# Gated delta rule: convolutions that read PSUM, key sums off TensorE, and more projection tiles within the triangular inverse

## The edit

- The convolutions read the projection's PSUM bank; ScalarE's eviction applies the last tap in place of a plain copy. The buffer `raw` is gone.
- The column sums (squares by VectorE, then one-column matmuls) are gone. Key sums come from the diagonal of `kk` by VectorE, `key_sums`, at the head of each group. Queries are transposed by TensorE within the inverse and squared and summed by ScalarE.
- The blocks of the inverse's first level are moved by four small DMAs into a zeroed buffer, in place of GpSimd's masking multiply.
- VectorE splits the last slab of a group's projection; GpSimd split four.
- 13 units ("projection tiles" in the kernel's words) of the next group lie within the inverse, where four did, and 51 in the scan.
- The squares of the outputs spread over the scan; the last chunk's come after `silu(g, 7)`, ahead of the decays. Roots, means and scaling come before the block inversion.

```diff
+            def turn_queries(g, j):
+                pe.wait_ge(*taken(12 * g + 10 + j))
+                for t in range(NT):
+                    mm = pe.transpose(psum[2 + j][:, t * P:(t + 1) * P], q_of[g % 2][j][:, t * P:(t + 1) * P], ident)
+                mm.then_inc(q_turned, 1)
...
-            column_sums(0)
...
+                next_tiles = iter([(n, k) for n in range(8) for k in range(KD)])
+                def next_group(count):
+                    if ahead:
+                        for n, k in itertools.islice(next_tiles, count):
+                            if k == 0 and n in (2, 3):
+                                pe.wait_ge(q_summed, 8 * g + 4 * n - 4)
+                            project(n, (k,))
...
-                                pe.wait_ge(level_ready, 4 * g + h + 1)
+                                pe.wait_ge(level_in, 64 * (g + 1))
...
+                    factor(0, chunks)
+                    factor(1, chunks)
                     if lv < 2:
-                        for h in range(HG):
-                            factor(h, chunks)
-                        for h in range(HG):
-                            update(h, chunks)
-                            if ahead and lv == 0 and h == 0:
-                                project(0, range(0, 2))
...
+                        next_group(1)
+                        factor(2, chunks)
+                        factor(3, chunks)
+                        if lv == 1:
+                            next_group(1)
+                        update(0, chunks)
+                        update(1, chunks)
+                        if lv == 0:
+                            next_group(2)
+                        update(2, chunks)
+                        update(3, chunks)
+                        turn_queries(g, lv)
                     else:
-                        factor(0, chunks)
-                        factor(1, chunks)
+                        next_group(2)
...
+                    next_group(2)
...
                     if ahead:
-                        project(2 * c, range(0, 5) if c else range(4, 5))
+                        next_group(4 if c else 5)
...
-                        project(2 * c, range(5, KD))
-                        if c == NCH - 1:
-                            column_sums(g + 1)
-                        project(2 * c + 1, range(0, 3))
+                        next_group(4 if c else 5)
...
-                        project(2 * c + 1, range(3, KD))
+                        next_group(64 if c == NCH - 1 else 4)
...
+            def query_sums(g, j):
+                act.wait_ge(q_turned, 2 * g + j + 1)
+                for t in range(NT):
+                    rows = psum[2 + j][:, t * P:(t + 1) * P]
+                    act.activation(rows, rows, ACT.Square, accum_out=square_sums(g)[:, 4 * j + t:4 * j + t + 1]).then_inc(q_summed, 1)
...
                 silu(g, 7)
+                if g:
+                    out_squares(g - 1, v_of[(g + 1) % 2], (NT - 1,))
                 logs_and_exps()
                 act.wait_ge(key_cols, 3 * g + 1)
...
+            def key_sums(g):
+                if g:
+                    dve.wait_ge(blocks_moved, PER_GROUP * g)
+                for j in range(2):
+                    dve.wait_ge(kk_ready, 4 * g + j + 1)
+                    own.did(dve.tensor_tensor(R2(spare), R2(kk[:, j, :]), masks[:, 0:1, :].to_broadcast([P, NT, P]), ALU.mult))
+                    own.settle()
+                    ins = dve.tensor_reduce(square_sums(g)[:, 8 + 4 * j:12 + 4 * j], R2(spare), AX.X, ALU.add)
...
+                if g:
+                    scaled_outs(g - 1, v_of[(g + 1) % 2])
                 invert_blocks(g)
...
-                for h in range(HG):
-                    pool.wait_ge(a_ready, 4 * g + 4)
-                    pool.tensor_tensor(R2(level_A[h]), R2(A_T[:, h, :]),
-                                       masks[:, 7:8, :].to_broadcast([P, NT, P]), ALU.mult).then_inc(level_ready, 1)
                 pool.wait_ge(inverted, g + 1)
-                pool.wait_ge(vb_ready, 4 * g + 4)
-                if g:
-                    pool.wait_ge(ssq_ready, 4 * g)
                 split_lo(6 * g + 6)
                 split_lo(6 * g + 7)
                 if g + 1 < GROUPS:
-                    for n in range(8, 12):
-                        if n == 11:
-                            pool.wait_ge(conv_done, 8 * g + 16)
+                    for n in range(8, 11):
                         split_lo(6 * g + n)
```

More of the change, by code:

```diff
@@ L188, in build @@
         z_T, at = cut(at, HG, S)
-        raw, at = cut(at, 3, S)
+        level_A, at = cut(at, HG, S)
         k_rows, at = cut(at, 2, S)
@@ L192, in build @@
         kq, at = cut(at, 2, S)
-        spare, at = cut(at, 2, S)
+        spare, at = cut(at, S)
         A_T, at = cut(at, HG, S)
@@ L215, in build @@
         level_P = lambda h: squares[h]
-        level_A = [raw[:, 0, :], raw[:, 1, :], raw[:, 2, :], spare[:, 0, :]]
         z_of = lambda g, h: gate_out[:, 4 * g + h, :] if g < GROUPS - 1 else z_T[:, h, :]
-        blocks_in, blocks_out = [spare[:, 1, 256 * n:256 * n + 256] for n in range(2)]
+        blocks_in, blocks_out = [spare[:, 256 * n:256 * n + 256] for n in range(2)]
         block_rows = lambda v: v.rearrange("p (j i) -> p j i", j=BLK)
@@ L233, in build, with conv_of @@
         diagonal = A_T.rearrange("p h (t c) -> p (h t) c", t=NT), Y_T.rearrange("p h (t c) -> p (h t) c", t=NT)
+        below = level_A.rearrange("p h (t c) -> p (h t) c", t=NT)
+        def conv_of(g, n):
+            dst = (q_of[g % 2] + k_of[g % 2])[n] if n < 4 else v_of[g % 2][:, n - 4, :]
+            return dst, 2 * g + n if n < 2 else 8 + 2 * g + n - 2 if n < 4 else 16 + 4 * g + n - 4
         def block_view(tensor, b):
@@ L259, in build @@
         silu_done = sem("silu_done")
-        l2_sq = sem("l2_sq")
+        q_turned, q_summed = sem("q_turned"), sem("q_summed")
         l2_rms = sem("l2_rms")
-        sums_done, key_logs, key_cols, o_mean = sem("sums_done"), sem("key_logs"), sem("key_cols"), sem("o_mean")
+        key_logs, key_cols, o_mean = sem("key_logs"), sem("key_cols"), sem("o_mean")
         rows_hi, rows_ready = sem("rows_hi"), sem("rows_ready")
@@ L269, in build @@
         a_ready, blocks_moved, inverted, y_cleared = sem("a_ready"), sem("blocks_moved"), sem("inverted"), sem("y_cleared")
-        level_ready = sem("level_ready")
+        level_in = sem("level_in")
         xt_done, xt_ready = sem("xt_done"), sem("xt_ready")
@@ L342, in taken @@
         def taken(c):
+            if c < 12 * GROUPS and c % 12 < 8:
+                return conv_done, 8 * (c // 12) + c % 12 + 1
             if c in by_vector:
@@ L546, in move_blocks @@
                 sp.dma_start(blocks_in, blocks_d).then_inc(blocks_moved, 16)
+                sp.wait_ge(y_cleared, 1)
+                for b in range(0, P, 2 * BLK):
+                    r, c = slice(b, b + BLK), slice(b + BLK, b + 2 * BLK)
+                    sp.dma_start(below[r, :, c], diagonal[0][r, :, c]).then_inc(level_in, 16)
                 sp.wait_ge(inverted, g + 1)
@@ L549, in move_blocks @@
                 sp.wait_ge(blocks_moved, PER_GROUP * g + 160)
-                sp.wait_ge(y_cleared, g + 1)
+                sp.wait_ge(y_cleared, g + 2)
                 for b in rows_of_sync:
@@ L951, in _ @@
                 pe.wait_ge(silu_done, 8 * g + 4)
-                pe.wait_ge(rows_ready, 1)
-                for j in range(2):
-                    for n in range(2):
+                pe.wait_ge(rows_ready, 2)
+                for n in range(2):
+                    for j in range(2):
                         rhs = (k_T, q_T)[n]
@@ L963, in _ @@
                 for h in range(HG):
[L964 removed]
+                    pe.wait_ge(kk_ready, 4 * g + (1, 3, 2, 4)[h])
                     pe.matmul(R2(psum[4 + h][:, :]), ident_r, negmask_r.unsqueeze(1).to_broadcast([P, NT, P]), start=True, stop=False)
[L966 to L967 removed]
+                    mm = pe.matmul(psum[4 + h][:, :], pick[:, 4 * g + h:4 * g + h + 1].to_broadcast([P, P]), head_rows, start=False, stop=True)
                     mm.then_inc(gb_done, 1)
[L969 removed]
                 project(9, range(KD))
@@ L976, in _ @@
                 for h in turn_order:
+                    if h == turn_order[2]:
+                        project(10, range(0, 2))
                     if h % 2 == 0:
@@ L984, in _ @@
                     mm.then_inc(vt_done, 1)
-                project(10, range(KD))
+                project(10, range(2, KD))
                 project(11, range(KD))
@@ L1008, in factor @@
                             if lv == 0:
-                                pe.wait_ge(level_ready, 4 * g + h + 1)
-                        A, Y = level_A[h] if lv == 0 else A_T[:, h, :], turned_Y(g, h)
+                                pe.wait_ge(level_in, 64 * (g + 1))
+                        A, Y = level_A[:, h, :] if lv == 0 else A_T[:, h, :], turned_Y(g, h)
                         for t in ts:
@@ L1029, in _ @@
```

(117 more changed lines are left out.)

7 lines of the change are left out of this document (removed).

## The computation

```python
def gated_deltanet_mixer(h, w_in, conv_w, a_log, dt_bias, norm_w, w_out):
    proj = h @ w_in                                   # 512 x 1024 by 1024 x 6176
    qkv, z, b_logit, a_logit = jnp.split(proj, ...)
    qkv = jax.nn.silu(causal_depthwise_conv(qkv, conv_w))   # 4 taps
    q, k, v = jnp.split(qkv, [GDN_QK, 2 * GDN_QK], axis=-1)
    q, k = l2_normalize(q), l2_normalize(k)           # each serves two value heads
    beta, g = sigmoid(b_logit), -exp(a_log) * softplus(a_logit + dt_bias)
    o = chunked_gated_delta_rule(q, k, v, g, beta)
    return (rms_norm(o, norm_w) * silu(z)) @ w_out

def chunked_gated_delta_rule(q, k, v, g, beta):       # per head and chunk
    # decay = exp(G_i - G_j) for i >= j, G the running sum of g
    # (1 + strict_lower(beta k k^T * decay)) u = beta v: a triangular solve
    # then a scan over the chunks:
    #   v_new = u - w s;  o = q_dec s + (q k^T * decay) v_new
    #   s = s * state_decay + k_dec^T v_new
```

## Baseline

| | before |
|---|---|
| median of three runs | 1871.92 us (1871.51 to 1878.3) |
| profiled execution | 1876.45 us, its span 1874.7 us |
| PE busy | 1826.9 us, 97% |
| DVE busy | 1068.6 us, 57% |
| ACT busy | 709.6 us, 38% |
| POOL busy | 150.0 us, 8% |
| mean granted TensorE clock | 0.983 |

### One profiled run, no edit

How to read it: one execution, slowest core, us unless ns; L and a number is a source line. 1 busy time by engine, 2 the same in 40 slices (tenths; PEclk the granted TensorE clock), 3 DMA queues, 4 the chain that set the end, 5 groups by cost and what they waited for, 6 DMA issues and landing times.

```text
span 1874.7 us, 26769 instructions
## 1 busy us (share of the span) xinstructions
PE 1826.9 (97%) x10668; PEld 1470.0 (78%) x10668; DVE 1068.6 (57%) x1782; ACT 709.6 (38%) x1293; POOL 150.0 (8%) x65
## 2 busy tenths in 40 slices
PE   8999999999999999999999999889999999999998
PEld 5778778888887788888888787448876778888887
DVE  5558656686645744444453655752623487777434
ACT  5543544535445312112124623664413432222333
POOL 0033323233102000000000000000000000000000
PEclk9999999999999999999999999899999999999999
DMA  5412221122134332232233351003422323223321
GB/s 186 81 36 70 55 69 58 46 68 57 47 135 113 101 109 93 90 110 90 90 109 94 88 113 45 1 26 110 135 68 82 99 68 101 100 90 99 104 73 62
DMA packets 178833, 157.94 MB, mean 84 GB/s; under 512 B 32625, under 2 KB 175534, under 8 KB 178698
## 3 DMA queue, kind: packets, MB, share of 16 engines
q1 hardware_dynamic: 168320, 152.61, 26.4%
q0 software_dynamic: 1248, 3.19, 1.2%
q10 hardware_dynamic: 9163, 0.72, 0.4%
HBM read 152.77 MB, written 3.73 MB: 83 GB/s over the span
## 4 chain that ended last, share of the span: by engine, by line
PE 86%; DVE 8%; ACT 4%; issue 2%; DMA 1%; SPq 0%; DVEq 0%; ACTq 0%
PE bank L724 13%; PE bank L725 13%; PE bank L726 13%; PE bank L825 5%; PE bank L827 5%; PE bank L826 5%; PE bank L714 4%; PE bank L896 4%; PE bank L898 4%; PE bank L897 4%; DVE arena L2329 1%; PE bank L1003 1%; PE bank L1014 1%; PE bank L1025 1%; DVE arena L2291 1%
## 5 line engine op out<-in xcount | busy, mean ns | idle before, releaser
L1457 ACT ACTIVATE w_hi<-ring 128x2048 fp32r<-128x2048 f32 x122 | 233.5, 1914 | 545.2 <-PE bank L726 390.9
L724 PE MATMUL bank<-h_hi,w_hi 128*128 128x512 f32 x1056 | 413.0, 391 | 2.2 <-DVE w_lo L2045 2.0
L726 PE MATMUL bank<-h_hi,w_lo 128*128 128x512 f32 x1056 | 411.0, 389 | 0.0
L725 PE MATMUL bank<-h_lo,w_hi 128*128 128x512 f32 x1056 | 410.9, 389 | 0.0
L2045 DVE TENSOR_TENSOR w_lo<-ring,w_hi 128x2048 fp32r<-128x2048 f32 x99 | 226.6, 2289 | 254.8 <-ACT w_hi L1457 254.8
L724 PEld LDWEIGHTS bank<-h_hi,w_hi 128*128 128x128 f32 x1056 | 198.2, 188 | 47.3 <-issue 4.6
L726 PEld LDWEIGHTS bank<-h_hi,w_lo 128*128 128x128 f32 x1056 | 198.2, 188 | 41.4
L725 PEld LDWEIGHTS bank<-h_lo,w_hi 128*128 128x128 f32 x1056 | 198.3, 188 | 41.2 <-issue 0.5
L2755 POOL TENSOR_TENSOR w_lo<-ring,w_hi 128x2048 fp32r<-128x2048 f32 x23 | 105.5, 4587 | 1224.3 <-ACT w_hi L1457 1129.5
L825 PE MATMUL bank<-h_hi,w_hi 128*128 128x512 f32 x432 | 169.8, 393 | 1.6 <-DVE arena L2715 1.0
L827 PE MATMUL bank<-h_hi,w_lo 128*128 128x512 f32 x432 | 168.2, 389 | 0.0
(11 more groups left out here) (417 smaller groups left out, 2521.5 us busy)
## 6 DMA issues: line engine op xcount, KB each, us to landing
ring<-in_sc_w_in SPq DMA_DIRECT2D x32, 1024.0 KB, 5.4
ring<-in_gdn_w_in SPq DMA_DIRECT2D x24, 1024.0 KB, 5.4
ring<-in_w_up SPq DMA_DIRECT2D x22, 1024.0 KB, 5.1
ring<-in_gdn_w_out SPq DMA_DIRECT2D x8, 1024.0 KB, 5.0
ring<-in_sc_w_out SPq DMA_DIRECT2D x8, 1024.0 KB, 4.9
ring<-in_w_down SPq DMA_DIRECT2D x8, 1024.0 KB, 5.2
ring<-in_w_in SPq DMA_DIRECT2D x4, 1024.0 KB, 5.6
ring<-in_w_mk SPq DMA_DIRECT2D x4, 1024.0 KB, 5.3
```

Source lines behind the costliest of these rows:

```text
L724: pe.matmul(o, a_hi(k), b_hi(k), start=(k == tiles[0]), stop=False)
L725: pe.matmul(o, a_hi(k), b_lo(k), start=False, stop=False)
L726: mm = pe.matmul(o, a_lo(k), b_hi(k), start=False, stop=(k == tiles[-1]))
L1457: act.activation(w_hi[:, plan[n]["pair"], :], ring[:, n % 2, :], ACT.Copy).then_inc(w_hi_ready, 1)
```

## Expected

TensorE was taken to bound the kernel in the delta rule. Column sums net of query transposes 15 us, plus 7 us in the inverse, minus 2 us for fresh waits, made 20 us less: 1852 us, range 1842 to 1864.

## Measured

The edit saved 1.0% of the run time.

The kernel after took 1853.78 us (1851.07 to 1854.47, four runs) where that of before took 1871.72 us: ratio 0.9897, 95% interval 0.9878 to 0.9917. On a second occasion it took 1851.28 us against 1871.59 us, ratio 0.9883 (0.9863 to 0.9904). 1852 us had been forecast.

What follows compares the result with a forecast made beforehand.

Steps and rivals of the forecast that it cites:

- The price of the 32 query transposes: Within the inverse: 32 query transposes come in exchange for the column sums and give back about 4 us.
- The step that failed: Inverse: nine more units among the small matmuls fill gaps and hold the clock; 10.8 us within reach, 7 us taken.
- The clock's share: Inverse: after one standing place a slice has 0.60 of the clock, 1.6 us of the 3.6 us per group.
- the delivery of instructions: Gaps between the inverse's small matmuls, 2 us a group: perhaps instruction delivery beside a weight load.
- The charge for fresh waits: Ahead of decays and block inversion: squares and output scaling now come first, blocks return about when TensorE asks; 2 us charged.
- The way to a slower kernel: QK products don't speed up, blocks some 4 us late in three groups, clock drops, scan loses 12 us: 1882 us; slower 0.05.
- the main term: Four places of column sums: 14 us of matmuls and 5 us of clock removed, about 4 us back for transposes; net 15 us.

## Looking back

### Why the prediction was right

**The main cause.** The gain is the removal of the column sums, four blocks of 32 one-column matmuls. Taken out of the kernel before, with nothing else changed but a constant in place of their sums, the time fell from 1871.6 to 1847.3 us; put back into the kernel after as dead work, it rose from 1851.3 to 1870.0 us, level with before (ratio 0.9998, 0.9983 to 1.0013). Each block held TensorE for 3.5 us, and behind each the granted clock fell: slices of 4 us at 0.62, 0.77, 0.71 and 0.71 in the kernel before. The granted clock has two levels here, 2.4 GHz (1.00) and 1.2 GHz (0.5); a slice with a figure between them holds some of each. With 15 wide matmuls of nearly the same total length in the same places the clock stayed at 1.00 behind them and the time was 1860.7 us instead of 1870.0; 6.4 us of that difference lie at the four places.

The Trainium skill, "TensorE: Matmul & The Clock Gate", section "What's actually happening", says that the clock is gated by how busy TensorE has recently been. These traces agree that the preceding work decides, but PE counts as busy all through the thin blocks, so that column didn't warn.

**The column sums were sized right: 19 us forecast, 20.2 us found.** The forecast was 14 us of matmuls and 5 us of clock behind three of four blocks. The stages shortened by 4.8 us at the start and 15.4 us in three scans, moved work left out; the drop followed the fourth block as well, at the start of the delta rule. The price of the 32 query transposes that replace them in part, 4 us, fits as well: four of them let the next matmul start after 0.41 us at full clock, which makes 3.3 us for all, and later where the clock was low.

**The step that failed: nine more units (of three wide matmuls each) among the small matmuls of each triangular inverse were to recover 7 us; they recovered none that the runs can show.** With the units back where they had been, the kernel took 1849.1 us, not more than the kernel after (1851.3 and 1853.8 us on two occasions). In the three groups that have units, the inverses took 65.9 us with the units back; in two traces of the kernel after they took 65.9 and 65.5 us, the 39 units more that lie there by the stages' bounds (26.6 us) left out.

The gaps between small matmuls that name no releaser are 5.6 us with the units back and 5.5 and 6.7 us in the kernel after, against 8.3 us in the kernel before and 5.0 us in the kernel before without its column sums, whose inverses are the same: the wide matmuls between the small ones did not do away with them. The clock's share, which the prediction counted too, is as unsteady: over these three inverses it cost about 5 us in the kernel before, nothing in the one without its column sums, and about 3 and 2 us in the two traces of the kernel after.

Over all four groups, and without the moved units, the inverses even became 4.7 us longer than before in one trace and 1.4 us in the other. The 4 us of the query transposes now lie there, and with them a wait that the prediction put at nothing: small matmuls stand 2.9 us for ScalarE's copies where it was 0.5 us. The longest of these waits, 1.4 us, lies in the last group, where ScalarE squares queries and writes the high parts of three split operands just before the copies and no units of a next group are left to fill in. What causes the gaps without a releaser stays open; that they come from the delivery of instructions was only guessed, and no run here tests it.

**The charge for fresh waits, 2 us, was right in what it named and wrong in its sum.** The waits came: TensorE stands 4.2 us for VectorE ahead of the output transposes and 2.5 us for the inverted blocks. But the four heads, the stages from a group's key products to its inverse, are 2.5 us shorter in all, 1.6 us of it in the first group, which has no outputs to transpose. A part that the prediction passed over paid for some of the waits: the second bias matmul of each bank, raised from 64 to 128 rows, lets each group's eight matmuls follow at 0.23 us instead of 0.43, 1.5 us a group. It isn't a gain in the kernel's time: with 64 rows put back the kernel took 1850.0 us. The first head became 1.3 us longer, and in the others the waits for VectorE vanished instead.

**The way to a slower kernel did not come, for the reason given.** The four QK products on VectorE fell from 5.78 to 2.49 us with GpSimd's masking gone, where 2.5 to 2.9 us were expected; so the blocks came 0.8 to 0.9 us late and not 4. The Trainium skill, "SBUF — State Buffer", section "SBUF: two separate sides", says that a VectorE instruction with two SBUF inputs and a GpSimd instruction reading SBUF exclude each other at a shared port. The two durations agree with that, and in the kernel before the masking ran from 213.06 us, beside the products that began at 212.90 us; no run put the masking back by itself.

So the mechanism of the main term was right, but the total was hit in part by luck, because two errors offset: 7 us of fill that were not there, against 1 us more from the column sums and 4.5 us between the forecast and the found sum of the heads.

### What to carry to other kernels

Where TensorE is nearly always busy, look for stretches in which it does little per instruction: a block of one-column matmuls cost its own length and then the clock behind it, here 3.5 us and 1.7 us. Test that by putting the block back as dead work and once more as wide work of equal length; the difference at the places of the block is the clock. A gap without a releaser is not shown to be a shortage of work: here 13 units in place of four left 5.5 and 6.7 us of such gaps in two traces. And compare a stage in two traces of the same kernel before explaining a few microseconds of it: here the inverses of one kernel took 117.3 and 114.0 us.

### What the runs showed of the hardware that was not expected

- A 64-row matmul between 128-row ones starts 0.43 us after its neighbour, a 128-row one with as many columns 0.23 us. Filling up the rows with zeros made the group's eight matmuls 1.5 us shorter. The weight load of the 64-row matmul started together with it (87.20 us), that of the 128-row one 0.22 us ahead (86.82 and 87.04 us). The Trainium skill, "TensorE: Matmul & The Clock Gate", section "The mechanism", says that weight loads overlap running matmuls only when their row groups differ, though the same section also names a background weight buffer. The traces differ from the first: loads for all 128 rows ran ahead while matmuls over the same 128 rows were running, and only the mixed ones did not.
- A stretch in which PE shows as 4.00 us busy of 4.00 us, nearly all of it one-column matmuls, was followed by a slice at 0.57 of the clock; behind the other three such blocks the slices stood at 0.67 to 0.69. The busy share alone doesn't tell whether the clock will hold.
